# Last projection's input split: low parts taken from VectorE to GpSimd, and ScalarE's squares put ahead of the last high parts

## The reference, cut to what the change touches

Two transformer-like blocks follow each other on 2048 tokens of width 1024. The change lies where one RMS norm feeds a projection: after the first block's mixer (the MLP's input), and after its gated embedding, where `norm_final` and the second block's own norm come one on the other before `w_in`.

## Time and profile before

| | |
|---|---|
| median of 3 runs | 3579.11 us (3578.23 to 3581.76) |
| the profiled execution's own time | 3578.23 us |
| span of the profiled execution | 3576.1 us |
| TensorE matmul busy | 3328.4 us, 93% |
| TensorE weight load busy | 2710.9 us, 76% |
| VectorE busy | 1833.6 us, 51% |
| ScalarE busy | 1113.8 us, 31% |
| GpSimd busy | 1454.8 us, 41% |
| granted TensorE clock, mean | 0.970 |

### The profile page before, as it was taken

One profiled execution on the slowest core, in us unless ns is written; L12 is line 12 of the kernel. 1 busy time (PEld: TensorE's weight loads), 2 busy tenths in 40 slices (PEclk: granted clock), 3 DMA queues, 4 the chain that ended last, 5 costly groups with the idle time before them and its releaser, 6 DMA issues. The chain is left out here.

```text
span 3576.1 us, 43962 instructions
## 1 busy us (share of the span) xinstructions
PE 3328.4 (93%) x16545; PEld 2710.9 (76%) x16545; DVE 1833.6 (51%) x2219; ACT 1113.8 (31%) x1675; POOL 1454.8 (41%) x1014
## 2 busy tenths in 40 slices
PE   5457999999999899999999999999899999698799
PEld 5445878888888778888878888888778888376687
DVE  8784145545555666860135544555656960454411
ACT  4112133333333441112123333333441111566400
POOL 6810216566666312233225556666412231243422
PEclk9779999999999999999999999999999999898899
DMA  3135111111111213233211111111203231426543
GB/s 121 19 59 143 47 47 54 49 51 53 52 48 53 65 53 107 100 101 132 105 51 48 50 50 53 53 47 53 65 30 124 100 111 55 164 61 210 160 134 113
DMA packets 151460, 285.28 MB, mean 80 GB/s; under 512 B 16128, under 2 KB 91136, under 8 KB 149920
## 3 DMA queue, kind: packets, MB, share of 16 engines
q1 hardware_dynamic: 135200, 241.37, 22.2%
q10 hardware_dynamic: 16128, 42.08, 3.1%
HBM read 218.86 MB, written 64.55 MB: 79 GB/s over the span
## 5 line engine op out<-in xcount | busy, mean ns | idle before, releaser
L1670 PE MATMUL ps_job<-AHL,WH 128*128 128x512 f32 x4480 | 1381.2, 390 | 22.4 <-POOL WL L1243 20.8
L1243 POOL TENSOR_TENSOR WL<-WR,WH 128x1024 fp32r<-128x1024 f32 x216 | 523.1, 2422 | 1201.5 <-ACT WH L940 1200.0
L1670 PEld LDWEIGHTS ps_job<-AHL,WH 128*128 128x128 f32 x4480 | 841.2, 188 | 200.3 <-issue 18.7
L1670 PE MATMUL ps_job<-AHL,WL 128*128 128x512 f32 x2240 | 872.2, 389 | 0.0
L940 ACT CAST WH<-WR 128x1024 fp32r<-128x1024 f32 x216 | 227.0, 1051 | 1050.7 <-PE ps_job L1670 854.7
L1670 PEld LDWEIGHTS ps_job<-AHL,WL 128*128 128x128 f32 x2240 | 420.9, 188 | 87.4
L1430 DVE SCALAR_TENSOR_TENSOR ps_job<-ps_job,RB 128x1024 f32<-128x1024 f32 (+1 forms) x80 | 79.9, 1017 | 409.6 <-PE ps_job L1670 396.1
L1358 DVE TENSOR_TENSOR VS<-ps_job,VS 128x1024 f32<-128x1024 f32 x32 | 39.1, 1222 | 381.2 <-PE ps_job L1670 377.9
L1263 POOL TENSOR_TENSOR OPS_L<-VS,OPS_H 128x1024 fp32r<-128x1024 f32 (+2 forms) x96 | 193.8, 2035 | 55.8 <-ACT OPS_H L1066 51.3
L1767 PE MATMUL ps_job<-OPS_H,WH 128*128 128x512 f32 x512 | 199.5, 390 | 0.7 <-POOL WL L1243 0.7
L1767 PE MATMUL ps_job<-OPS_H,WL 128*128 128x512 f32 x512 | 199.4, 389 | 0.0
(11 more groups left out here) (431 smaller groups left out, 5800.9 us busy)
## 6 DMA issues: line engine op xcount, KB each, us to landing
WR<-in_wall SPq DMA_DIRECT2D x248, 512.0 KB, 3.5
fm_scratch<-VS ACTq DMA_DIRECT2D x32, 512.0 KB
tm_scratch<-VS ACTq DMA_DIRECT2D x28, 512.0 KB
s_U<-in_x_group SPq DMA_DIRECT2D x8, 1024.0 KB, 14.1
s_mt<-z_scratch SPq DMA_DIRECT2D x64, 128.0 KB, 5.2
X<-in_x_feat SPq DMA_DIRECT2D x2, 4096.0 KB, 14.9
m_oz<-tm_scratch SPq DMA_DIRECT2D x8, 1024.0 KB, 8.2
o_x<-x_scratch SPq DMA_DIRECT2D x16, 512.0 KB, 5.6
```

The source lines that it names most:

```text
L1243: pool.tensor_tensor(dst, raw, src.bitcast(F32), ALU.subtract).then_inc(raw_free, 1)
L1670: last = pe.matmul(out, l, r, start=(k == 0 and i == 0), stop=(k == k_tiles - 1 and i == 2))
```

```diff
--- before.py
+++ after.py
@@ -837,6 +837,7 @@
     CU = nc.alloc_sbuf_tensor_at("CU", [P, 2, C_TAPS - 1 + TB], F32, offset=x_at)
     CV = nc.alloc_sbuf_tensor_at("CV", [P, 2, TB], F32, offset=x_at + cu_n)
     MX = nc.alloc_sbuf_tensor_at("MX", [P, 2, M_TAPS - 1 + TB], F32, offset=x_at + cv_n + cu_n)
+    gained_at = lambda k: Tt[:, 4 + k % 2]
     R1 = halves(Tt[:, 0])
     X_PARTS = (slice(0, 3), slice(3, KD))
     assert cu_n <= 3 * TB * 4
@@ -861,7 +862,7 @@
     hi_done, raw_free = sem("w_hi_done"), sem("w_raw_free")
     job_done, sg_done, mix_done, xadd = sem("job_done"), sem("sg_done"), sem("mix_done"), sem("x_added")
     sq_done, acc_done, ln_done, r_done = sem("sq_done"), sem("acc_done"), sem("ln_done"), sem("r_done")
-    ah_done, al_done, xfin = sem("ah_done"), sem("al_done"), sem("x_final")
+    t_done, ah_done, al_done, xfin = sem("t_done"), sem("ah_done"), sem("al_done"), sem("x_final")
     relu_done, v_done, fh_done, fl_done = sem("relu_done"), sem("v_done"), sem("fh_done"), sem("fl_done")
     tt_done, ws_done, weh_done, wel_done = sem("tt_done"), sem("ws_done"), sem("weh_done"), sem("wel_done")
     p_done = {p: sem(f"p{p}_done") for p in (1, 2, 3, 5, 6, 7)}
@@ -1009,9 +1010,9 @@
                 for k in range(KD - 2):
                     hi_part(0, k)
                 for k in range(KD - 2, KD):
+                    squares(k, k, k + 1)
+                for k in range(KD - 2, KD):
                     hi_part(0, k)
-                for k in range(KD - 2, KD):
-                    squares(k, k, k + 1)
                 act.preload_act_table_set("natural_log_exp_and_others")
                 inverse_rms(JOB_STAT1, 1, halves(RB[:]))
 
@@ -1131,10 +1132,11 @@
                     ple_gate(m)
                     if m and m < KD - 1:
                         last_squares(m - 1)
-                for k in range(2, KD):
+                for k in range(2, KD - 1):
                     hi_part(2, k)
                 for k in (KD - 2, KD - 1):
                     last_squares(k)
+                hi_part(2, KD - 1)
                 act.preload_act_table_set("natural_log_exp_and_others")
                 last_norms()
                 tok = slice(tb * TB, (tb + 1) * TB)
@@ -1250,6 +1252,11 @@
             for tb in range(NB):
                 w0 = tb * N_TILE
 
+                def lo_part(k):
+                    pool.wait_ge(ah_done, 24 * tb + (16 + k + 1))
+                    pool.wait_ge(t_done, 8 * tb + (k + 1))
+                    pool.tensor_tensor(AL[:, k], gained_at(k), AH[:, k].bitcast(F32), ALU.subtract).then_inc(al_done, 1)
+
                 with pool.Fori(0, N_GLU // 2) as b:
                     for s in range(2):
                         wlo(w0 + 2 * b + (s + 2), s)
@@ -1312,6 +1319,8 @@
                 with pool.Fori(0, KD // 2) as b:
                     for s in range(2):
                         wlo(w0 + 2 * b + (TILE_PLE + 4 + s), s)
+                for k in range(KD):
+                    lo_part(k)
                 with pool.Fori(0, N_FM // 2 - 1) as b:
                     for s in range(2):
                         wlo(w0 + 2 * b + (TILE_FM + s + 2), s)
@@ -1381,6 +1390,12 @@
                     dve.wait_ge(ah_done, 24 * tb + (8 * i + k + 1))
                     dve.scalar_tensor_tensor(AL[:, k], X[:, k], gains[:, GAIN_OF[i], k:k + 1], AH[:, k].bitcast(F32),
                                              ALU.mult, ALU.subtract).then_inc(al_done, 1)
+
+                def gained(k):
+                    dve.wait_ge(xadd, N_XADD * tb + (2 + XADD_OF[2] + k + 1))
+                    if k >= 2:
+                        dve.wait_ge(al_done, 24 * tb + (16 + k - 1))
+                    dve.tensor_scalar(gained_at(k), X[:, k], gains[:, GAIN_OF[2], k:k + 1], None, ALU.mult).then_inc(t_done, 1)
 
                 def last_sums(k):
                     for n, acc in ((16 + 2 * k, RB1), (17 + 2 * k, RB2)):
@@ -1558,18 +1573,17 @@
                     group(fg, False)
                 group(F_GROUPS - 1, True)
                 for m in range(KD):
+                    if m == KD - 1:
+                        for k in range(2):
+                            gained(k)
                     scale_gate(m)
                     if m and m < KD - 1:
                         last_sums(m - 1)
-                    if m == KD - 1:
-                        lo_part(2, 0)
                     mix(JOB_PLE, KD, m, m % 2)
-                for k in range(1, 4):
-                    lo_part(2, k)
                 for k in (KD - 2, KD - 1):
                     last_sums(k)
-                for k in range(4, KD):
-                    lo_part(2, k)
+                for k in range(2, KD):
+                    gained(k)
                 last_norms()
 
                 def slot_free(j):
```

## The result

| | before | after |
|---|---|---|
| median | 3578.74 us (3578.23 to 3581.76) | 3601.55 us (3600.85 to 3606.31) |
| ratio to before | | 1.006, 95% interval 1.0048 to 1.0072 |
| span of the profiled execution | 3576.1 us | 3602.3 us |
| TensorE matmul busy | 3328.4 us | 3339.5 us |
| GpSimd busy | 1454.8 us | 1498.9 us |

The kernel became 22.8 us slower, where 13.9 us were forecast. The profiled execution after starts the dense part 2.2 us later than the one before, ahead of all that the change touches; that is the scatter of single executions.

What follows compares the result with a forecast made beforehand. TensorE was taken to bound both places, waiting for the activation tile by tile. 3579.1 us plus 4 at the MLP's input, 9.4 between gate and projection, and some for GpSimd slowed beside VectorE gave 3593 us, range 3587 to 3600.

Steps and rivals of the forecast that it cites:

- the sum: Whole kernel: 3579.1 + 4 (MLP's input) + 9.4 (between gate and projection), and some for GpSimd slowed beside VectorE: 3593 us.
- The MLP's order: MLP's input: with the squares first, high parts of tiles 6 and 7 come 2.0 us later and TensorE waits; 4 us in all.
- The late high part: Between gate and projection: ScalarE's last high part moves behind its squares; TensorE stands some 5 us, low passes start about 1326.
- GpSimd's low parts: Between gate and projection: the last six run from about 1315.8 to 1330.5; third job 4.7 us later a block, 9.4 in all.
- VectorE's chain of the norm: Between gate and projection: VectorE's factor chain, held until GpSimd's sixth low part, ends about as late as GpSimd's path.
- The overlap: Between gate and projection: delays in ScalarE and GpSimd overlap and don't add; 4.7 us a block, 9.4 us in all.
- what comes behind: Behind the MLP's input and the gate-to-projection place: no wait is of a size to take the loss back.

Runs made afterwards that it cites:

- the run without the clashes: The full change with X times gain also writing its sum and the first factor's square replaced by multiplying statistic by it twice; 3598.36 us against 3578.78 us.

## Why the prediction was right in direction and too small in size

The change made the kernel 22.8 us slower (3578.74 to 3601.55 us); 3593 us were forecast, 3587 to 3600 us as the range. Of this some 16 us arise between the gate and the last projection (7.70 and 8.65 us in the two token blocks of the profiled execution) and 4 to 7 us at the MLP's input (3.46 and 3.37 us there).

**The main cause.** TensorE now stands waiting for operands that come later, and runs at half clock behind the waits. In block 0 it waits 1.73 us at the MLP's input for the high part of tile 6, and between gate and projection 4.63 us for the high part of tile 7 and 2.14 us for GpSimd's last low part. Between gate and projection the two delays run beside each other, and each alone is enough. With only ScalarE's last high part moved behind its squares, the kernel took 3593.19 us, 13.4 us more than before; with only the low parts moved to GpSimd it took 3599.98 us, 20.2 us more. Together at this place they cost about 16 us, not 34. That is less than GpSimd's part alone, for with the late high part GpSimd's third low part starts 11.1 us behind the start of the stretch instead of 12.2 us, and the low pass of block 0 ran at full clock.

**What failed.** Two terms of the sum. TensorE's clock had none, and GpSimd being slowed beside VectorE was named but given only the 0.5 us between the added terms (3592.5 us) and the forecast. The sum lacked 9.8 us of the 23.2 us that the four places show in the profiled execution. By an estimate from its rows about 6 us of them are half clock (1.6 and 1.5 us at the MLP, some 1.6 us in each block at the gate), and the rest is the two engines holding each other up. This fits the run without the clashes, which still took 19.6 us more than the kernel before: the 13.4 us of the sum and the clock.

**The MLP's order, forecast 2.0 us a block.** The wait was sized right: with this reordering alone the kernel took 3583.46 us against 3579.81 us, and the pass was 1.9 us longer in each block. In the profiled execution of the full change it was 3.4 us longer, as TensorE ran at a granted clock of 0.52 for 3.4 us behind its 1.73 us wait. The forecast had no term for the clock.

**The late high part, forecast as a wait of some 5 us.** It was 4.63 us. But behind it eight products ran at half clock, and those up to the statistic took 9.91 us instead of 8.28 us. In the kernel with the late high part alone the third job came 6.4 us later in each block: the wait, and 1.6 us of clock.

**GpSimd's low parts, forecast 2.45 us each.** The forecast had the last six take 14.7 us, one right behind the other. They took 17.65 us, as they and VectorE's products between them held each other up: VectorE's product waited behind a running subtraction (2.81 us instead of 0.75 us), and the next subtraction then started 0.7 us late or took 2.75 us instead of 2.40 us; the last one, beside the square of the norm's factor, took 3.33 us. With the products in a form that does not clash, 1.28 us each, and nothing else changed in the kernel with the low parts alone on GpSimd, the six took 14.95 us instead of 17.49 us. The Trainium skill, page "SBUF — State Buffer", section "Who interferes with whom", states this: the two engines share one pair of ports; a VectorE operation in a two-port mode, which a `tensor_scalar` can enter, and a GpSimd operation exclude each other, and the later waits for the earlier to end; a VectorE operation with two inputs in SBUF contends with a GpSimd operation that reads SBUF; one with at most one such input, outside those modes, does not. The traces agree in all three cases: 2.81 us for the first kind, 2.51 us instead of 1.23 us for the square of the norm's factor with its two SBUF inputs, and 1.23 us, with GpSimd busy beside it, for the product that took the square's place and reads one of its inputs from PSUM.

The forecast then let the first job end near 1331 us (times of block 0 in the kernel before), and the weight's copy (1.05 us) and low part (2.45 us) follow. These terms give 1334.5 us for the third job and not the 1335.2 us that it went on with, which hid 0.7 us of the shortfall.

**VectorE's chain of the norm, said to be held until GpSimd's sixth low part and to end "about as late".** In block 0 it ended last: the third job's weight came 0.47 us behind the end of the low pass. It was held not by GpSimd's sixth low part but by the statistics, as VectorE stood 0.83 us for ScalarE's first factor. Tile 7's first product came 4.78 us later than before (the wait of 4.63 us for the most part), the clock cost 1.63 us up to the statistic, and the square of the factor lost 1.28 us to GpSimd: together 7.69 us, and block 0 shows 7.70 us. The forecast gave this chain no sum of its own. GpSimd's own chain lies just beside it: without the last 0.47 us it would be 7.2 us. With both clashes taken away the gate stretch was 32.1 and 32.3 us, that of the late high part alone, and the whole kernel took 3598.36 us against 3578.78 us.

**The overlap, and what comes behind.** That the delays of ScalarE and GpSimd overlap and don't add was right, as the two runs of one part each show. That nothing behind takes the loss back was right as well: from the third job of block 0 to the MLP of block 1 it is 541.3 us in both kernels, and from the statistic to the third job 12.46 us with the late high part alone and 12.47 us before.

**What the sum lacked, block by block.** In block 0 the missing terms are 1.6 us of clock at the MLP, and at the gate 1.63 us of clock and 1.28 us of clash on the norm's chain (GpSimd's chain, 3 us longer than forecast, lies beside it). In block 1 the low pass lost 1.6 us more to the clock (18 products in 5.98 us instead of 4.37) and ended last; 0.95 us of it reach the third job. The clock could not simply be won back. With TensorE's waits filled by products of no use the high pass behind the gate ran at full clock, 8.29 us up to the statistic, and the two stretches at the MLP were 1.57 and 1.11 us shorter. But TensorE still waited for GpSimd in the low pass, the clock fell there (6.92 us instead of 4.37), the gate stretches were 1.88 and 1.21 us longer, and the kernel took 3602.85 us against 3579.81 us, no less than the full change.

What stays open: why the clock fell behind a 1.73 us wait in one execution and not behind a wait of 1.74 us in another. It fell in all six passes looked at that had the unfilled 4.6 us wait.

## What to carry to other kernels

Putting work ahead of an operation that TensorE waits for costs the wait and, behind it, often a stretch at half clock (1.6 us behind a wait of 4.63 us here); put a number on both, and look whether a later wait sets the end anyway before filling the first. When an operation is split between VectorE and GpSimd, their times beside each other are not their times alone: count every pair that overlaps as nearly one behind the other, unless VectorE's form reads only one input from SBUF and is a slower one like the 1.28 us form here. Where two delays arrive at the same wait, taking back one of them shows little; each has to be tried alone against the kernel before.

## What the hardware showed that was not expected

- The granted clock fell to 0.5 for about 3.4 us behind a TensorE wait of 1.73 us; behind another wait of 1.74 us it stayed at 1.00. A pass fed in small pieces, with waits of 1.6 to 2.7 us between two products each, ended at half clock too (18 products in 6.43 us instead of 4.37).
- A VectorE operation of 0.75 us took 2.81 us beside GpSimd, and one of 1.28 us on the same data took 1.28 us. The slower form made six rounds of the pair 2.5 us shorter (17.49 to 14.95 us).
